# Splitting neighbouring weight pieces of the down projection with one instruction, in slots fixed per product

**Profiler page.** The page is one execution under the profiler, slowest core; times in us unless marked ns, Lnnn a source line. Parts: engine busy times, 40 slices in busy tenths (PEclk is TensorE's granted clock), DMA queues, the critical chain, the costliest instruction groups (busy, mean ns, idle before and its releaser), DMA issues.

```text
span 2086.8 us, 35359 instructions
## 1 busy us (share of the span) xinstructions
PE 2035.7 (98%) x14064; PEld 2001.3 (96%) x14064; DVE 1178.7 (56%) x1811; ACT 883.0 (42%) x1581; POOL 778.5 (37%) x594
## 2 busy tenths in 40 slices
PE   8999999999999999999999999999999899999998
PEld 6999999999999999999999999999999899999998
DVE  7433555555664532777712434767676667776654
ACT  6444444444433332666711234434344544444531
POOL 0111111111111122222222134555555799999830
PEclk9999999999999999999999999999999999999999
DMA  8124334344344422111111133243444654444132
GB/s 289 54 83 158 124 117 175 129 117 178 105 147 156 110 65 69 46 40 45 41 52 51 52 124 114 103 155 141 143 152 164 219 166 155 155 145 145 59 137 83
DMA packets 99670, 248.44 MB, mean 119 GB/s; under 512 B 22683, under 2 KB 35335, under 8 KB 97427
## 3 DMA queue, kind: packets, MB, share of 16 engines
q1 hardware_dynamic: 99508, 246.20, 35.7%
HBM read 193.65 MB, written 54.87 MB: 119 GB/s over the span
## 4 chain that ended last, share of the span: by engine, by line
PE 82%; POOL 5%; DVE 4%; issue 3%; ACT 3%; DMA 2%; SPq 0%; ACTq 0%; POOLq 0%; DVEq 0%
PE ps L1778 27%; PE ps L1832 25%; PE ps L1191 22%; POOL dn_lo L2226 3%; PE ps L1270 1%; PE ps L1245 1%; PE ps L1229 1%; DMA dn_raw<-w_ds 1%; PE ps L1261 1%; PE ps L1859 1%; PE ps L1202 1%; PE ps L1212 1%; PE ps L1203 0%; PE ps L1849 0%; POOL w_lo L2208 0%
## 5 line engine op out<-in xcount | busy, mean ns | idle before, releaser
L1191 PE MATMUL ps<-act_lo,w_hi 128*128 128x352 f32 x1056 | 352.3, 334 | 1.3 <-ACT pe_stage L312 1.3
L1191 PE MATMUL ps<-act_hi,w_lo 128*128 128x352 f32 x1056 | 341.5, 323 | 0.0
L1191 PE MATMUL ps<-act_hi,w_hi 128*128 128x352 f32 x1056 | 340.8, 323 | 0.0
L783 POOL TENSOR_TENSOR w_lo<-w_raw,w_hi 128x1024 fp32r<-128x1024 f32 (+1 forms) x44 | 107.2, 2437 | 608.3 <-ACT w_hi L795 608.3
L2208 POOL TENSOR_TENSOR w_lo<-w_raw,w_hi 128x1024 fp32r<-128x1024 f32 (+1 forms) x54 | 133.3, 2469 | 377.2 <-ACT w_hi L1894 377.2
L1191 PEld LDWEIGHTS ps<-act_lo,w_hi 128*128 128x128 f32 x1056 | 200.0, 189 | 2.6 <-ACT pe_stage L312 1.6
L1191 PEld LDWEIGHTS ps<-act_hi,w_hi 128*128 128x128 f32 x1056 | 200.5, 190 | 0.1
L1191 PEld LDWEIGHTS ps<-act_hi,w_lo 128*128 128x128 f32 x1056 | 199.6, 189 | 0.0
L1832 PE MATMUL ps<-op_lo,dn_hi 128*128 128x264 f32 x896 | 185.0, 288 | 14.8 <-POOL dn_lo L2226 8.1
L1832 PE MATMUL ps<-op_lo,up_hi 128*128 128x264 f32 x896 | 183.6, 286 | 4.9 <-issue 3.9
L2379 DVE TENSOR_TENSOR x_res<-x_res,ps 128x528 f32<-128x528 f32 x208 | 141.6, 699 | 75.9 <-PE ps L1832 74.7
(11 more groups left out here) (319 smaller groups left out, 4404.3 us busy)
## 6 DMA issues: line engine op xcount, KB each, us to landing
hid_raw<-hid_dram SPq DMA_DIRECT2D x56, 528.0 KB, 4.0
w_raw<-w_qkv SPq DMA_DIRECT2D x36, 512.0 KB, 4.9
hid_dram<-hid_stage SPq DMA_DIRECT2D x16, 1056.0 KB, 5.0
probs_bc<-probs_dram SPq DMA_DIRECT2D x8, 2048.0 KB, 9.7
up_raw<-w_us SPq DMA_DIRECT2D x32, 512.0 KB, 6.5
dn_raw<-w_ds SPq DMA_DIRECT2D x64, 256.0 KB, 4.0
hid_dram<-hid_stage SPq DMA_DIRECT2D x16, 792.0 KB, 3.5
kcache<-kc SPq DMA_DIRECT2D x16, 512.0 KB, 4.2
```

Of the source, the lines that this page charges most:

```text
L783: pool.tensor_tensor(w_lo[:, b % 2, 0:nk], w_raw[:, b % 2, 0:nk], w_hi[:, b % 2, 0:nk].bitcast(F32), ALU.subtract).then_inc(S["wlo"], 1)
L1191: ins = pe.matmul(pj[c][:, 0:CH], w[:, b % 2, k], x[:, k, c * CH:(c + 1) * CH], start=k == 0 and x is act_lo, stop=k == KD - 1 and w is w_lo)
```

**Old kernel.**

| | before |
|---|---|
| median of three runs | 2085.67 us (2081.07 to 2087.2) |
| profiled execution, span | 2086.8 us |
| PE busy | 2035.7 us, 98% |
| DVE busy | 1178.7 us, 56% |
| ACT busy | 883.0 us, 42% |
| POOL busy | 778.5 us, 37% |

**Computes.**

```python
def _layer(x, pe, attend, ...):
    ...
    x = x + (jax.nn.sigmoid(ga) * a_out + jax.nn.sigmoid(gb) * b_out) @ w_o
    x = x + jnp.square(jax.nn.relu(_rms_norm(x, g_mlp) @ w_up)) @ w_down   # 1024 -> 4096 -> 1024, float32
    x = x + jax.nn.sigmoid(_rms_norm(x, g_ple) @ w_ple_gate) * (pe @ w_ple_in)
```

**Patch.** Going down, the pieces of products 1 and 2, 5 and 6, 7 and 4 lie side by side in memory; each pair is now split by one copy and one subtraction of twice the width, and product 3 by its own: four splits a unit in place of seven. The slots of a product are fixed: 1, 2, 5 and 6 have one slot each, and 7, 4 and 3 change places among the other four from unit to unit. A split may begin when the last strip that reads one of its slots has ended. Going up, pieces and slots stay as they were. All waits on low parts count splits in place of pieces.

```diff
+        self.splits = []
         for n, (r, m) in enumerate(self.order):
-            small = r >= NPAIR
-            x = count[small] % (8 if small else 4)
-            ...
+            if r < NPAIR:
+                self.splits.append((r, (m,)))
+            elif m in (1, 6, 7):
+                self.splits.append((r, {1: (1, 2), 6: (5, 6), 7: (7, 4)}[m]))
+                if m == 7:
+                    self.splits.append((r, (3,)))
+        self.slot, self.split_at, self.free, holder, count = {}, {}, [], [-1] * 8, 0
+        for x, (r, ms) in enumerate(self.splits):
+            free = -1
+            for m in ms:
+                if r < NPAIR:
+                    slot = count % 4
+                    count += 1
+                    places = [2 * slot, 2 * slot + 1]
+                else:
+                    late = 4 + 2 * (r % 2)
+                    slot = {1: 0, 2: 1, 5: 2, 6: 3, 7: late, 4: late + 1, 3: 10 - late}[m]
+                    places = [slot]
+                self.slot[r, m], self.split_at[r, m] = slot, x
+                free = max([free] + [holder[y] for y in places])
+                for y in places:
+                    holder[y] = self.at[r, m]
+            self.free.append(free + 1)
+        self.splits_after = {}
         at = -1
-        for n in range(4, NPIECE):
-            at = max(at, self.free[n] - 1)
-            self.pieces_after.setdefault(at, []).append(n)
+        for x in range(4, len(self.splits)):
+            at = max(at, self.free[x] - 1)
+            self.splits_after.setdefault(at, []).append(x)
...
+    def split(self, r, m):
+        return self.split_at[r, m] + 1
+
+    def all_split(self, r):
+        return max(self.split(r, m) for m in range(1, 8))
...
+    def split_of(x):
+
+        r, ms = U.splits[x]
+        src, at = (sums(r), ms[0] - 5) if ms[0] in (5, 6) else (raw(r), {1: 0, 2: 1, 7: 2, 4: 3, 3: 1}[ms[0]])
+        y, n = U.slot[r, ms[0]], len(ms)
+        hi, lo = (up_hi, up_lo) if r < NPAIR else (dn_hi, dn_lo)
+        return src[:, at:at + n], hi[:, y:y + n], lo[:, y:y + n]
...
-                sp.wait_ge(S["wlo_p"], U.done(r - 2, 4))
+                sp.wait_ge(S["wlo_p"], U.all_split(r - 2))
...
-            pe.wait_ge(S["wlo_p"], n + 1)
+            pe.wait_ge(S["wlo_p"], U.split(r, m))
...
-                act.wait_ge(S["strip"], U.free[n])
-            if m in (1, 2, 4):
+                act.wait_ge(S["strip"], U.free[x])
+            if ms == (7, 4):
+                act.wait_ge(*since(f"raw{r % 2}b", 16 * (r // 2 + 1)))
+                act.wait_ge(*since("wsum", 4 * r + 3))
+            elif m in (1, 2, 4):
...
-                for x in U.pieces_after.get(n, ()):
+                for x in U.splits_after.get(n, ()):
                     piece_lo(x)
-                    of, product = U.order[x]
-                    if product == 2 and of > NPAIR:
+                    of, products = U.splits[x]
+                    if 2 in products and of > NPAIR:
                         last_weight_sum(of)
-                    elif product == 5 and NPAIR <= of < NU - 1:
+                    elif products == (3,) and NPAIR <= of < NU - 1:
                         weight_sums(of + 1)
```

More of the change, by code:

```diff
@@ L1351, in __init__ @@
         assert len(self.order) == NPIECE
-        self.slot, self.free, holder, count = [], [], [-1] * 8, [0, 0]
+        self.splits = []
         for n, (r, m) in enumerate(self.order):
-            small = r >= NPAIR
-            x = count[small] % (8 if small else 4)
[L1356 to L1362, removed]
+            if r < NPAIR:
[22 more added lines that the diff above has]
+        self.splits_after = {}
         at = -1
-        for n in range(4, NPIECE):
-            at = max(at, self.free[n] - 1)
-            self.pieces_after.setdefault(at, []).append(n)
+        for x in range(4, len(self.splits)):
+            at = max(at, self.free[x] - 1)
+            self.splits_after.setdefault(at, []).append(x)
     def done(self, r, m):
         return self.at[r, m] + 1
+    def split(self, r, m):
+        return self.split_at[r, m] + 1
+    def all_split(self, r):
+        return max(self.split(r, m) for m in range(1, 8))
     def block(self, r):
@@ L1570, in sums, with piece @@
         return up_sum if r < NPAIR else dn_sum
-    def piece(n):
-        r, m = U.order[n]
-        src = sums(r)[:, m - 5] if m in (5, 6) else raw(r)[:, {1: 0, 2: 1, 7: 2, 4: 3, 3: 1}[m]]
+    def piece(r, m):
         hi, lo = (up_hi, up_lo) if r < NPAIR else (dn_hi, dn_lo)
-        return src, hi[:, U.slot[n]], lo[:, U.slot[n]]
+        return hi[:, U.slot[r, m]], lo[:, U.slot[r, m]]
+    def split_of(x):
[4 more added lines that the diff above has]
+        return src[:, at:at + n], hi[:, y:y + n], lo[:, y:y + n]
     def staged(r):
@@ L1709, in feed @@
             load_w(block["gt", 0])
-            sp.wait_ge(S["wlo_p"], U.done(NU - 2, 4))
+            sp.wait_ge(S["wlo_p"], U.all_split(NU - 2))
             load_w(block["gt", 1])
@@ L1802, in strip @@
             n = U.at[r, m]
-            whi, wlo = piece(n)[1:]
+            whi, wlo = piece(r, m)
             o, j = OPERAND[m], [k for _, k in HORDER].index(m)
@@ L1889, in split_hi @@
                 act.wait_ge(*since("relu", 3 * NPAIR))
-                act.wait_ge(S["wlo_p"], U.done(NPAIR - 1, 4))
+                act.wait_ge(S["wlo_p"], U.all_split(NPAIR - 1))
             elif b == block["gt", 1]:
@@ L2001, in operand_hi, with piece_hi @@
             act.activation(oh[o][:, k], src, ACT.Copy).then_inc(S["op_hi"], 1)
[L2003 to L2007, removed]
-            else:
-                act.wait_ge(S["strip"], U.free[n])
-            if m in (1, 2, 4):
+        def piece_hi(x):
+            r, ms = U.splits[x]
+            m = max(ms)
+            src, hi, lo = split_of(x)
+            if x < 4:
+                act.wait_ge(S["mm"], done("wo", KD - 2 + x // 2))
+            else:
+                act.wait_ge(S["strip"], U.free[x])
[3 more added lines that the diff above has]
+            elif m in (1, 2, 4):
                 act.wait_ge(*since(f"raw{r % 2}{'b' if m == 4 else 'a'}", 16 * (r // 2 + 1)))
@@ L2221, in add_gate_squares, with piece_lo @@
             pool.tensor_tensor(ssq3[:], ssq3[:], sq3[m][:], ALU.add).then_inc(S["ssq"], 1)
-        def piece_lo(n):
-            src, hi, lo = piece(n)
-            pool.wait_ge(S["whi_p"], n + 1)
+        def piece_lo(x):
+            src, hi, lo = split_of(x)
+            pool.wait_ge(S["whi_p"], x + 1)
             pool.tensor_tensor(lo, src, hi.bitcast(F32), ALU.subtract).then_inc(S["wlo_p"], 1)
@@ L2232, in weight_sums @@
                 pool.wait_ge(*since(f"raw{r % 2}{h}", 16 * (r // 2 + 1)))
-            pool.wait_ge(S["wlo_p"], U.done(r - 1, 5))
+            pool.wait_ge(S["wlo_p"], U.split(r - 1, 5))
             pool.wait_ge(*since("wsum", 4 * r))
@@ L2241, in last_weight_sum @@
             A, W = raw(r), sums(r)
-            pool.wait_ge(S["wlo_p"], U.done(r, 2))
+            pool.wait_ge(S["wlo_p"], U.split(r, 2))
             pool.wait_ge(*since("wsum", 4 * r + 3))
@@ L2346, in weight_sums @@
             else:
-                dve.wait_ge(S["wlo_p"], U.done(r - 1, 5))
+                dve.wait_ge(S["wlo_p"], U.split(r - 1, 5))
                 dve.wait_ge(*since("wsum", 4 * r))
@@ L2355, in last_weight_sum @@
             A, W = raw(r), sums(r)
-            dve.wait_ge(S["wlo_p"], U.done(r, 2))
+            dve.wait_ge(S["wlo_p"], U.split(r, 2))
             dve.wait_ge(*since("wsum", 4 * r + 3))
```

**Forecast.** TensorE's matmul floor of 10.1 us a unit binds late in the down half, GpSimd's low parts only in the first half. A 3.5 us loss and about as much given back meant no change: 2086 us, range 2071 to 2105.

**Outcome.** About level: a run takes 0.37% more time than it did.

The changed kernel takes 2092.86 us (median of five runs, 2092.04 to 2095.14) against 2085.67 us: the ratio is 1.0037, with a 95% interval of 1.0025 to 1.005. It is slower by about 7 us, where the forecast was 2086 us and no change; the time lies inside its range of 2071 to 2105.

What follows compares the result with a forecast made beforehand.

Steps and rivals of the forecast that it cites:

- the collision: VectorE's 1056-wide subtractions stretch a GpSimd instruction under them by about 1.1 us; one should fall between product 3 and product 1.
- the steady units: Down half: first-half units 10.6 to 11.7 us, about today's 10.75; some twelve later units 10.4 in place of 10.1.
- the shorter lead: Slots fixed per product cut the lead from eight strips to three or four; some twelve later units lose 3.5 us.
- fewer collisions at the start: Start of the down half: fewer overlaps of VectorE and GpSimd give back about as much as the 3.5 us lost.
- the chain: From product 3's end, pair copy, two splits, three weight sums and next (1,2) split: about 6.45 of 7.05 us, five strips.
- The gain: Down half: about 8 us, perhaps 12, can be won; expected back at the start: about as much as the 3.5 lost.

**Why the forecast of no change fell short.**

The changed kernel is 0.37% slower (0.25 to 0.50%), 2092.86 us. The forecast was 2086 us and no change, with 2071 to 2105 as range. The time lies in that range, but the range is 34 us wide, and the 7 us come from a place that the forecast's sum did not have.

**Main cause.** In the last units of the down half the paired low parts run on GpSimd under VectorE's low parts of the next product's operand, and hold VectorE longer because one instruction is twice as wide. With the last three of the 32 units split piece by piece again the kernel took 2085.92 us (ratio to before 1.0000); with pairs in the last four units alone it took 2094.16 us (1.0038), as slow as the whole change. In the trace VectorE's 1056-wide subtraction takes 1.31 us alone, 2.40 us beside 512-wide low parts, and 3.55 us beside the 1024-wide one that follows without a gap; residual additions queue behind it, and TensorE waits 2.73 us in unit 47. Before the gate product it waits 3.54 us, for a subtraction that ran beside an addition of squares on GpSimd and took 3.43 us, and is then granted 1.2 GHz for some 6 us (a granted clock of 0.53 over 6.3 us). With the same pieces released as late as in the change but 256 wide each, the two subtractions took 1.63 and 1.88 us and the kernel 2087.09 us (1.0001): the later start alone does not cost the 7 us. The 1.88 us were begun within 0.03 us of a 256-wide low part, as the 2.40 and 3.55 us were of the wider ones, so the width shows at the same relative start too: 0.57, 1.09 and 2.24 us lost beside 256, 512 and 1024 columns. What pairs would cost if they were split early in the last units was not tried.

The Trainium skill, "SBUF — State Buffer", section "Who interferes with whom", says that a VectorE instruction with two inputs in SBUF and a GpSimd instruction that reads SBUF exclude each other for a whole instruction, whichever began first. The trace agrees on the exclusion: the losses of 1.09 and 2.24 us are the 1.3 and 2.42 us of the GpSimd instruction beside it but for some 0.2 us, and the residual additions, with one input in PSUM, keep to 0.70 us. On the order it agrees where the starts are well apart: in the kernel before, VectorE began 0.56 us ahead and kept its 1.31 us, and GpSimd took 3.02 us for 2.42. The starts 0.01 to 0.02 us apart are too close to tell who was first.

**The step that failed: the collision was priced in one direction and in the steady units only.** The prediction let VectorE stretch GpSimd by 1.1 us and summed over units; that a wider GpSimd instruction holds VectorE for longer, and that VectorE has new work in the last units, stood in no term. That term is about 7 us by the run that undoes it, and 8.7 us by the same repair in the kernel whose weight sums come after the split of (1,2) (2087.1 us without it, over a spread of 8 us, and 2078.4 with it). In the trace of the change it is 9.4 us: 5.4 in units 46 and 47, and 3.9 behind them. The second part varies: in the run with pairs in the last four units alone, and in the one with pairs everywhere and the weight sums later, the stretch behind the last strip was only 1.5 us longer than before, not 3.9. It goes with where VectorE's last subtractions meet GpSimd's additions of squares, which no run varied by itself.

**The steady units came out nearly as forecast.** The prediction had some twelve late units lose 3.5 us to the shorter lead, and fewer collisions at the start give about as much back. In the traces units 32 to 45 took 145.63 us for 144.01, 1.6 us more, and units 16 to 31 took 179.82 for 183.80, 4.0 us less (about 1 us of it is within what units 16 to 19 vary). With the 9.4 us of the last units that makes the 7 us. With the last three units undone alone, the rest of the change came to nothing (1.0000), as forecast.

**The shorter lead: the chain was right, its full price larger.** The prediction said that from the end of product 3 a chain of a pair, product 3's piece, three weight sums and the next pair has about five strips, and that a collision makes it overrun: late units of 10.4 us. Its terms add up to 6.29 us where it wrote 6.45, and five strips of 1.44 us to 7.2 where it wrote 7.05. Late units came to 10.47 us, with the wait before product 1 as said, and the collision as priced: under VectorE's subtraction the first weight sum took 1.76 us in place of 0.73. With the weight sums taken out of the chain all such waits went and the kernel took 2087.1 us (1.0007), 5.8 us less; with the last three units undone as well the same step gave 7.5 us. About half of the 5.8 us came from units 16 to 19 (51.16 to 48.01 us), whose lead the forecast did not sum apart.

**The gain was there.** With both losses removed the kernel is faster than before, 2078.4 us (0.9965, interval 0.9952 to 0.9978). So with the two repairs the change gains about 7 us; without them the lead costs 6 to 7.5 us and the last units 7 to 9. The gain and the lead's full price are both larger than the 3.5 us that the forecast gave each, and they nearly cancel; that the steady part came out near zero is in part luck. Whether moving the sums alone helps the kernel before was not tried, so how much of the 7 us the pairs alone earn is not shown.

**What to carry to other kernels.**

Merging two instructions on GpSimd saves their fixed time, but doubles the time for which VectorE may be held; look for the stretch where VectorE has most to do with two inputs in SBUF and keep the pieces narrow there. Price a change at the two ends of a loop too, not only in its steady units: the last three units out of 32 decided this one. When a merge shortens a lead, look at what else stands in the chain behind the release, since moving work out of it that nobody waits for gave back 6 us here.

**What the runs showed of the hardware.**

VectorE's 1056-wide subtraction with both inputs in SBUF took 1.31 us with GpSimd idle. Begun within 0.03 us of a GpSimd subtraction of 256, 512 or 1024 columns it took 1.88, 2.40 and 3.55 us, that is 0.57, 1.09 and 2.24 us more: 2.1 to 2.2 ns for each column of the one instruction that GpSimd had under way. Begun 0.2 us into GpSimd's run of three 256-wide subtractions it took 1.63 us. Begun 0.56 us ahead of the 1024-wide one it kept its 1.31 us, and GpSimd's took 3.02 us for 2.42. I had expected the delay to be GpSimd's. A wait costs TensorE more than its length: after waits of 2.73 and 3.54 us close together the clock granted in the next 10 us was 0.70 on average, where after one of 1.73 us in the kernel before it stayed at 1.00.
